# Both SwiGLU output products as 2x2 blocks with seven block products, weight sums by accumulating transfers

### Which function is being tuned?

```python
def _swiglu(h, w_in, w_out):
    gate, up = jnp.split(h @ w_in, 2, axis=-1)     # h 512 x 1024, w_in 1024 x 5632
    return (jax.nn.silu(gate) * up) @ w_out        # w_out 2816 x 1024
...
for i in range(DEPTH):                             # DEPTH = 2
    ...
    x = x + jnp.concatenate([mix, cross], axis=-1) @ w_o[i]
    x = x + _swiglu(_rmsnorm(x, norm2[i]), w_ffn_in[i], w_ffn_out[i])
```

### What does the change do?

The output of a SwiGLU is formed in four pairs of output blocks. Within a pair the hidden features are cut in two halves of 11 blocks, the two output blocks are the two columns, and the tokens are cut in two halves of 256. Each 2x2 by 2x2 block product is done with seven block products (Winograd's form of Strassen's), each of 11 x 3 matmuls with 256 columns, into seven half banks. Three products use plain weight blocks and four use sums of blocks. VectorE forms the sums of hidden blocks (`pair_mixed`) while the hidden features are made. The weight sums are formed in the panel in the ring: GpSimd issues three accumulating transfers from device memory, waits for them, and then issues two that add one part of the panel to two others. So a panel is split in three steps (3, 2 and 2 of its four parts), into two of the three split buffers. ScalarE copies the first finished bank to SBUF, and VectorE combines the products and adds them to the residual. The third SwiGLU-like layer (`ff2_halves`) keeps the old form. GpSimd's sums of squares are cut up and put between the transfers of the panels.

```diff
+        def summed_panel(w_dram, pr, k0, kk):
+            q = kk * P
+            rows_of = lambda hf: slice((hf * FP + k0) * P, (hf * FP + k0 + kk) * P)
+            cols_of = lambda n: slice((2 * pr + n) * P, (2 * pr + n) * P + P)
+            p = panel(*[((lambda s, i=i: s[:, i * q:i * q + q].rearrange("p (k n) -> p k n", k=kk)),
+                         w_dram[rows_of(hf), cols_of(n)].rearrange("(k p) n -> p k n", p=P))
+                        for i, (hf, n) in enumerate(((1, 1), (0, 0), (1, 0), (0, 1)))])
+            plain_u, sum_u = unit(), unit()
+            four = lambda t: t[:, 0:4 * q].rearrange("p (f n) -> p f n", f=4)
+            raw = wring[:, p["slot"], :]
+            views = lambda u, cut: tuple(cut(four(t)) for t in (raw, w_hi[:, u["at"], :], w_lo[:, u["at"], :]))
+            p["plain"], p["summed"] = plain_u, sum_u
+            p["steps"] = []
+            for u, cut, opens, sums in ((plain_u, lambda v: v[:, 0:3, :], True, None),
+                                        (sum_u, lambda v: v[:, 0:4:3, :], True, "first"),
+                                        (sum_u, lambda v: v[:, 1:3, :], False, "second")):
+                st = dict(n=p["n"], slot=p["slot"], level=p["level"], m=len(splits), unit=u, opens=opens, sums=sums,
+                          flat=views(u, cut), nsum=3 * nsummed[0], raw=four(raw))
+                splits.append(st)
+                p["steps"].append(st)
+            nsummed[0] += 1
+            p["until"] = (split_lo, len(splits))
+            p["w"] = lambda u, i, k: tuple(t[:, u["at"], i * q + k * P:i * q + k * P + P] for t in (w_hi, w_lo))
+            return p
...
+        def out_pair(w_dram, pr):
+            ts = [tile("v") for _ in range(2)]
+            ps = [(summed_panel(w_dram, pr, k0, min(4, FP - k0)), k0, min(4, FP - k0)) for k0 in range(0, FP, 4)]
+            b_ = [4, 6, 7, 5] if pr % 2 else [(ts[0].n + i) % NBANK for i in range(4)]
+            return dict(n=pr, ts=ts, ps=ps, banks=[b_[0], b_[3], b_[1], b_[2]])
...
+            def weights_summed(w):
+                st = w["steps"][1]
+                q4, (d_, a_, b_, c_) = st["raw"], w["parts"]
+                done_ = 80 * (st["nsum"] // 3)
+                pool.wait_ge(split_lo, st["m"])
+                for to, (_, src) in ((d_[0], c_), (c_[0], a_), (b_[0], a_)):
+                    nc.gpsimd.dma_start(to, src, accum_op=ALU.add).then_inc(w_sum, 16)
+                pool.wait_ge(w_sum, done_ + 48)
+                for i in (1, 2):
+                    nc.gpsimd.dma_start(q4[:, i, :], q4[:, 0, :], accum_op=ALU.add).then_inc(w_sum, 16)
+            def paired(f):
+                nm, jobs, pairs, l, then = f
+                ws = [w for pr in pairs for w, _, _ in pr["ps"]]
+                sums(nm)
+                weights_summed(ws[0])
+                if f is ffn[1]:
+                    weights_summed(ws[1])
+                    sums(mem2_norm)
+                k = 1
+                for n in range(2 if f is ffn[1] else 1, len(ws)):
+                    weights_summed(ws[n])
+                    if n in (4, 7, 10) and f is ffn[0] or n in (4, 5) and f is ffn[1]:
+                        to = 2 * (n // 3) if n != 5 else 4
+                        sums(then, to, k)
+                        k = max(k, to)
+                sums(then, None, k)
+            paired(ffn[0])
...
+            def paired_sum(f):
+                nm, jobs, pairs, l, then = f
+                for pr in pairs:
+                    ts, ps, (x0, x1, x2, x3) = pr["ts"], pr["ps"], pr["banks"]
+                    if pr["n"] == 2 and f is ffn[1]:
+                        gemm(mem2_jobs[0:1], mem2_norm)
+                        read_out(pe, pairs[1]["ts"][0:1])
+                        row_sums(mem2_norm)
+                        gemm(mem2_jobs[1:], mem2_norm)
+                    if pr["n"] == 2 and f is ffn[0] or pr["n"] == 3:
+                        read_out(pe, pairs[pr["n"] - 2]["ts"][0:1])
+                    if pr["n"] == 3 and f is ffn[1]:
+                        pe.wait_ge(d_root, mem2_norm["r"] + 1)
+                    begun_banks = set()
+                    def product(w, u, i, k0, kk, st, b, hf):
+                        if b not in begun_banks and (pr["n"] == 0 or pr["n"] == 2 and f is ffn[1]):
+                            read_out(pe, [tiles[ts[0].n - NBANK + (b - ts[0].n) % NBANK]])
+                        v = bank[b][:, hf * M:hf * M + M]
+                        for k in range(kk):
+                            wk = w["w"](u, i, k)
+                            for a_, b_ in ((0, 0), (0, 1), (1, 0)):
+                                last = mm(v, wk[a_], pair_in[b_][k0 + k][:, st, :], start=b not in begun_banks,
+                                          stop=(w is ps[-1][0] and k == kk - 1 and a_ == 1), skip_group_check=True)
+                                begun_banks.add(b)
+                        return last
+                    for w, k0, kk in ps:
+                        ends = w is ps[-1][0]
+                        if pr["n"] == 0:
+                            pe.wait_ge(q_lo, l * FP + k0 + kk)
+                        pe.wait_ge(split_lo, w["steps"][0]["m"] + 1)
+                        product(w, w["plain"], 1, k0, kk, 0, x0, 0)
+                        product(w, w["plain"], 2, k0, kk, 1, x2, 0)
+                        product(w, w["plain"], 0, k0, kk, 6, x3, 0).then_inc(panel_read, 1)
+                        pe.wait_ge(split_lo, w["steps"][1]["m"] + 1)
+                        last = product(w, w["summed"], 0, k0, kk, 3, x0, 1)
+                        if ends:
+                            last.then_inc(first_done, 1)
+                        product(w, w["summed"], 3, k0, kk, 4, x1, 1)
+                        pe.wait_ge(split_lo, w["steps"][2]["m"] + 1)
+                        last = product(w, w["summed"], 1, k0, kk, 5, x1, 0)
+                        if ends:
+                            last.then_inc(acc_full, 1)
+                        product(w, w["summed"], 2, k0, kk, 2, x2, 1).then_inc(acc_full if ends else panel_read, 1)
...
                     w = splits[at[0]]
-                    act.wait_ge(landed[w["slot"]], w["level"])
-                    if at[0] >= NSPLIT:
-                        act.wait_ge(*splits[at[0] - NSPLIT]["read"])
-                    A(w_hi[:, at[0] % NSPLIT, 0:w["size"]], wring[:, w["slot"], 0:w["size"]], ACT.Copy).then_inc(split_hi, 1)
+                    raw, hi, _ = w["flat"]
+                    if w["sums"] is None:
+                        act.wait_ge(landed[w["slot"]], w["level"])
+                    else:
+                        act.wait_ge(w_sum, 80 * (w["nsum"] // 3) + (48 if w["sums"] == "first" else 80))
+                    if w["opens"] and w["unit"]["n"] >= NSPLIT:
+                        act.wait_ge(*units[w["unit"]["n"] - NSPLIT]["read"])
+                    A(hi, raw, ACT.Copy).then_inc(split_hi, 1)
                     at[0] += 1
...
+            def pair_high(l, i):
+                act.wait_ge(q_mix, l * FP + i + 1)
+                A(pair_in[0][i], QB[i % 2][:, 0:NSET, :], ACT.Copy).then_inc(q_hi, 1)
...
+                    for i in range(len(pr["ps"])):
+                        split_to(split_next(pairs, pr, i))
+                        if i == 0 and pr["n"] and not (pr["n"] == 2 and f is ffn[1]):
+                            normed(pairs[pr["n"] - 1])
+                    if f is ffn[1] and pr["n"] == 0:
+                        act.wait_ge(d_lo, mem2_norm["c"] + KC)
+                    if pr["n"]:
+                        act.wait_ge(evac_v, pairs[pr["n"] - 1]["ts"][1].order + 1)
+                    act.wait_ge(first_done, 4 * l + pr["n"] + 1)
+                    A(pair_t[:, 0:2, :], sets(bank[pr["banks"][0]][:]), ACT.Copy).then_inc(first_copied, 1)
+                normed(pairs[3])
...
+            def pair_mixed(l, i):
+                b11, b21, b22, t1, t3, t2, t4, b12 = (QB[i % 2][:, j, :] for j in range(8))
+                dve.wait_ge(q_prod, l * FT + 2 * i + 2)
+                V.tensor_tensor(QB[i % 2][:, 3:5, :], QB[i % 2][:, 0:4:2, :], QB[i % 2][:, 7:8, :].broadcast_to([P, 2, M]),
+                                ALU.subtract).then_inc(pair_sum, 1)
+                dve.wait_ge(pair_sum, 2 * (l * FP + i) + 1)
+                V.scalar_tensor_tensor(t2, b22, -1.0, t1, ALU.mult, ALU.subtract).then_inc(pair_sum, 1)
+                dve.wait_ge(pair_sum, 2 * (l * FP + i) + 2)
+                V.scalar_tensor_tensor(t4, t2, -1.0, b21, ALU.mult, ALU.subtract).then_inc(q_mix, 1)
+            def pair_low(l, i):
+                dve.wait_ge(q_hi, l * FP + i + 1)
+                V.tensor_tensor(pair_in[1][i], QB[i % 2][:, 0:NSET, :], pair_in[0][i], ALU.subtract).then_inc(q_lo, 1)
+            def pair_added(l, pr):
+                k = 2 * pr["n"]
+                ts, (x0, x1, x2, x3) = pr["ts"], [sets(bank[b_][:]) for b_ in pr["banks"]]
+                p1, p5, y_, u2, u3, c21, c22 = (pair_t[:, j, :] for j in range(7))
```

(166 more changed lines are left out.)

43 lines of the change are left out of this document (15 added, 28 removed).

### What does the profiler show before the change?

The page is one execution under the profiler, slowest core; times in us unless marked ns, Lnnn a source line. Parts: engine busy times, 40 slices in busy tenths (PEclk is TensorE's granted clock), DMA queues, the critical chain, the costliest instruction groups (busy, mean ns, idle before and its releaser), DMA issues.

```text
span 2199.4 us, 36353 instructions
## 1 busy us (share of the span) xinstructions
PE 2087.7 (95%) x15617; PEld 1133.7 (52%) x15617; DVE 1133.5 (52%) x1744; ACT 830.0 (38%) x1350; POOL 278.4 (13%) x343
## 2 busy tenths in 40 slices
PE   7998899999999999899999999999998989999998
PEld 3666554444444344689844444454565435444444
DVE  4875755454433466665544545334746465655221
ACT  4334764222222665332242223233435335323122
POOL 2321331000001010222210000001012122000000
PEclk9999999999999999999999999999999999999999
DMA  6451003333222312000023332331420021332220
GB/s 153 122 154 39 2 1 101 110 96 104 96 98 89 96 56 77 21 23 4 3 83 109 96 106 98 113 125 58 134 77 20 20 77 57 98 115 96 97 95 38
DMA packets 203843, 173.61 MB, mean 79 GB/s; under 512 B 20416, under 2 KB 179332, under 8 KB 203684
## 3 DMA queue, kind: packets, MB, share of 16 engines
q1 hardware_dynamic: 202778, 170.34, 25.4%
q10 hardware_dynamic: 906, 0.96, 0.2%
HBM read 169.18 MB, written 2.10 MB: 78 GB/s over the span
## 4 chain that ended last, share of the span: by engine, by line
PE 81%; DVE 8%; ACT 6%; issue 4%; POOL 1%; DMA 0%; ACTq 0%; DVEq 0%; SPq 0%; POOLq 0%
PE banks L1145 44%; PE banks L1192 17%; PE banks L1467 5%; PE banks L1246 2%; ACT w_hi L1753 1%; PE banks L1479 1%; PE banks L1266 1%; DVE w_lo L2320 1%; PE banks L1224 1%; PE banks L1655 1%; PE banks L1207 1%; ACT arena L1855 1%; PE banks L1579 1%; PE banks L1305 1%; ACT arena L2154 1%
## 5 line engine op out<-in xcount | busy, mean ns | idle before, releaser
L1145 PE MATMUL banks<-arena,w_hi 128*128 128x512 f16 (+1 forms) x2160 | 628.2, 374 | 8.0 <-DVE arena L2340 3.8
L2320 DVE TENSOR_TENSOR w_lo<-wring,w_hi 128x2048 bf16<-128x2048 f32 (+3 forms) x162 | 357.5, 2208 | 463.5 <-ACT w_hi L1753 461.6
L1753 ACT ACTIVATE w_hi<-wring 128x2048 f16<-128x2048 f32 (+3 forms) x162 | 294.7, 1822 | 436.3 <-PE banks L1192 255.3
L1145 PE MATMUL banks<-arena,w_lo 128*128 128x512 f16 (+1 forms) x1080 | 403.9, 374 | 0.0
L1192 PE MATMUL banks<-arena,w_hi 128*128 128x512 f16 x1216 | 361.6, 379 | 2.2 <-DVE arena L2613 1.1
L1145 PEld LDWEIGHTS banks<-arena,w_hi 128*128 128x128 f16 x2160 | 211.2, 98 | 254.7 <-issue 7.0
L993 POOL TENSOR_TENSOR arena<-arena,ntmp 128x512 f32<-128x512 f32 (+1 forms) x79 | 101.9, 1290 | 1246.9 <-ACT ntmp L1783 1240.6
L1192 PE MATMUL banks<-arena,w_lo 128*128 128x512 f16 x608 | 230.4, 379 | 0.0
L1145 PE MATMUL banks<-h_hi,w_hi 128*128 128x512 f16 (+1 forms) x576 | 219.5, 381 | 6.9 <-DVE w_lo L2320 5.5
L1145 PE MATMUL banks<-h_lo,w_hi 128*128 128x512 bf16 (+1 forms) x576 | 219.2, 381 | 0.0
L1145 PE MATMUL banks<-h_hi,w_lo 128*128 128x512 f16 (+1 forms) x576 | 219.1, 380 | 0.0
(11 more groups left out here) (404 smaller groups left out, 2732.8 us busy)
## 6 DMA issues: line engine op xcount, KB each, us to landing
wring<-in_w_ffn_in SPq DMA_DIRECT2D x88, 512.0 KB, 4.9
wring<-in_w_ff SPq DMA_DIRECT2D x32, 1024.0 KB, 5.1
wring<-in_w_ffn_out SPq DMA_DIRECT2D x20, 1024.0 KB, 4.9
wring<-in_rw_w_in SPq DMA_DIRECT2D x11, 1024.0 KB, 5.1
wring<-in_w_in SPq DMA_DIRECT2D x11, 1024.0 KB, 5.0
wring<-in_nsa_w_in SPq DMA_DIRECT2D x7, 1024.0 KB, 6.6
wring<-in_w_mem_kv SPq DMA_DIRECT2D x4, 1024.0 KB, 5.2
wring<-in_w_o SPq DMA_DIRECT2D x4, 1024.0 KB, 5.0
```

What stands on the lines that cost most here:

```text
L1145: last = mm(v, p[0], p[1], start=(i == 0), stop=(i == len(prods) - 1))
L1753: A(w_hi[:, at[0] % NSPLIT, 0:w["size"]], wring[:, w["slot"], 0:w["size"]], ACT.Copy).then_inc(split_hi, 1)
L2320: V.tensor_tensor(w_lo[:, sl, 0:w["size"]], wring[:, w["slot"], 0:w["size"]], w_hi[:, sl, 0:w["size"]], ALU.subtract).then_inc(split_lo, 1)
```

### How long did it take before?

| | before |
|---|---|
| time, median of 3 | 2202.23 us |
| span of the profiled execution | 2199.4 us |
| TensorE (PE) busy | 2087.7 us, 95% |
| VectorE (DVE) busy | 1133.5 us, 52% |
| ScalarE (ACT) busy | 830.0 us, 38% |
| GpSimd (POOL) busy | 278.4 us, 13% |
| DMA, mean over the span | 79 GB/s |
| chain that ended last: PE | 81% |
| first layer's output product | 595.5 us to 709.5 us |

### Faster or slower?

New time over old: 1.1037, so slower.

The changed kernel takes 2430.92 us (median of 4, 2426.67 to 2434.40) against 2203.59 us for the kernel before: a ratio of 1.1037, 95% interval 1.1015 to 1.1059, 227 us slower. The forecast was 2190 us.

The account below looks back on a forecast made before the run. The prediction took TensorE to bound both output products. From 2202 us it took 26 us of matmul time and added 14 us (12 us of panel stalls, 2 us of tails), giving 2190 us, range 2174 to 2228 us.

Parts of the forecast that it names:

- 12 us of stalls on transfers: In the output products' weight panels: 0.5 us lost per panel, 12 us over 24 panels.
- The gain on TensorE: Both output products: 924 matmuls of 256 columns take 100.9 us instead of 113.8, removing 25.8 us for two layers.
- 2 us for all such tails: Longer tails, added to the forecast time as 2 us.
- The room in the chain: Inside a weight panel: about 16 us, splits take about 5, leaving 10 to 11 us for both accumulating rounds.
- the term of 0.5 us lost per panel: In each weight panel: transfers just about fit the room, so 0.5 us is lost, over 24 panels.
- The price of a transfer: GpSimd's accumulating rounds per panel: 5 to 6 us for three transfers and 4 for two, estimated from plain loads.
- strongest other case: Accumulating transfers at half speed or waiting on GpSimd's issue: 2 us stall per panel, 2224 us; slower by over 0.5%: 0.31.
- the rival: For changed order with plain copies: latency of two GpSimd-issued rounds still sets the period, 2240 us or more; no chance given.

### Why was the prediction wrong?

**Main cause: the weight sums by transfers were put into a chain of splits and waits that runs once per panel, 18.8 us long on the mean, where TensorE needs 8.5 us.** With the transfers left out and everything else kept, the kernel took 2188.8 us instead of 2430.9 us: they and the waits for them cost 242 us, against a gain of 13.6 us that the seven-product form gave (2202.4 to 2188.8 us). The chain was the plain split of a panel, three accumulating transfers (8.4 us on the mean), two more (4.9 us), and the splits of the sums; once per pair VectorE's combining of the finished products stood in it too. That the kernel without transfers comes near the forecast of 2190 us is chance: the forecast counted 12 us of stalls on transfers, and this kernel has none.

**The gain on TensorE: right, and then partly lost.** The forecast took 12.9 us off each output product by the rate of 256-column matmuls, 0.109 us. Without transfers the first product took 101.4 us for a forecast of 100.9 us. But only 13.6 of 25.8 us reached the end. Of the 12.2 us that are missing, 5.9 us are a wait ahead of the second product, where VectorE has to finish the low parts of the hidden sums before it empties the banks that TensorE needs. The forecast had 2 us for all such tails. Another 5.5 us go behind the second product: in the profiles the kernel without transfers leaves it 17.3 us ahead of the kernel before (1489.3 against 1506.5 us) and ends 11.8 us ahead. No run shows the cause of that.

**The room in the chain: the step that failed.** The forecast let the plain split of a panel start as soon as the panel two before it had been read, which left 16 us for the chain and two panels in flight. That is the rule of the buffers. From it came the term of 0.5 us lost per panel, where 10.1 us were lost (242 us over 24 panels). The order on ScalarE and VectorE was not asked: both go through the steps in one fixed order, and the plain step of the next panel stands behind the last summed step of this one. ScalarE waited for transfers there (126.1 us for the first round in the first product, 47.5 us for the second), and the next plain split, which GpSimd needs before it issues anything, waited with it. So the period was the whole chain and not half of it. In the first product's waits no split waited for TensorE, which is the mark that the buffers were not the limit. With only the order of the steps changed to what the forecast had assumed, the kernel took 2321.1 us, 110 us less. That is still 132 us above the kernel without transfers, 5.5 us per panel, so the 0.5 us would have failed with this order too, and the price of the transfers has its part.

**The price of a transfer: too low.** The forecast had 5 to 6 us and 4 us for the two rounds; they took 8.4 and 4.9 us on the mean of the first product. It named the true reason in its strongest other case: accumulating transfers used 7.2 us of the DMA engines per megabyte and plain copies by the same issuer 3.1 us. Plain copies in their place, order untouched, gave 2336.3 us, 95 us less. The second round of two transfers left out gave 2337.4 us, 93 us less. The Trainium skill, DMA: Bandwidth & Descriptors, section Anatomy of one DMA — SWDGE (gpsimd) path, gives 2.0 us plus bytes over 436,000 per transfer. By that, as an estimate from the page, a transfer of 256 KB would take 2.6 us. This case agrees for plain copies inside SBUF (2.6 us to landing, 3.2 us with the order changed as well), less so from device memory (3.8 us), and not for accumulating ones (3.4 and 5.4 us), for which that section has no figure.

**The forecast's strongest other case: right in kind, far too small.** It said that accumulating transfers run at half the speed, with 2 us of stall per panel and 2224 us. Measured were 10.3 us more than TensorE's 8.5 us per panel in the first product. Less than half the speed was there, by the DMA engines' time per megabyte, but it was applied to a chain of which two were thought to run at a time. No case of the forecast had the whole chain as the period, and its range ended at 2228 us.

**Behind the chain stands a second limit.** With the order changed, the DMA engines were busy 88% of a stretch of 120 us in the first product, 63.0% with accumulating, and a panel still took 13.7 us. One product adds 14.4 MB (half of 28.84) and loads 11.5 MB (four parts of a panel for five additions). At 7.3 and 3.5 us per megabyte, as an estimate, that is 146 us even with engines that are never idle, 12.2 us per panel, where the kernel before needs 9.5 us. So even a good order could not have won with these transfers. With the order changed and plain copies together, 2255.3 us, the engines were busy 63% and this limit was gone. Whether it was what set the 13.7 us is not shown: copies also land sooner, and GpSimd, which waits for a panel's first round before it issues anything else, stood 57.8 us for that and hardly ever for a split.

**TensorE's clock fell, but beside the path.** In the changed kernel's first product the granted clock was 0.80 on the mean (0.74 to 0.85 in slices of 20 us), a mix of stretches at 1.2 and at 2.4 GHz, where the engine stood idle in between; in the kernel without transfers, where it hardly stood, it was 1.00 (2.4 GHz). The same matmuls were busy 129.3 us instead of 101.0 us, 28 us more. Yet in the changed kernel's profile no instruction waits for a matmul of the new products, where in the kernel without transfers 41 splits do. The slower matmuls filled time in which TensorE would have waited for weights anyway. What runs behind the last split of a product does count; in the first product that is 2.4 us (820.1 to 822.5 us), most of it at 2.4 GHz. In the two kernels with the changed order, with sums and with copies, splits wait for TensorE again, so there the clock (0.86 and 0.91 in the first product) can have a share, which was not measured.

**Open: the last 67 us,** between 2255.3 us (order changed and plain copies) and 2188.8 us (no transfers). In and right after the first product GpSimd waited 40.1 us for first rounds to land and 30.4 us for squares that the next norm needs, and splits waited 41.3 us for TensorE and 39.8 us for transfers. The time lay in the range that had been set down for the rival, that the latency of two rounds issued by one engine still sets the period. No run took these apart, such as one with the squares taken out from between the transfers.

### What carries over to other kernels?

When two engines pass work through a ring of buffers, write down both rules of when a step may start: which buffer it needs, and what stands in front of it in its engine's own order; a wait for a transfer in that order holds all the steps behind it. If the step behind is the one that lets the next transfer start, the period is the sum of the chain, and free buffers do not shorten it. Put that step ahead of the wait, and price an accumulating transfer by a run of its own before it takes the place of work on an engine that has idle time: here it cost 7.2 us of the DMA engines per megabyte and a plain load 3.5 us.

### What did the runs show of the hardware?

- An accumulating transfer issued by GpSimd used 2.3 times the DMA engines' time of a plain copy of the same bytes by the same issuer (7.2 against 3.1 us per megabyte), in 4.7 times as many packets (41856 against 8960).
- It also keeps GpSimd longer: 1.3 us per issue of the first round (94.5 us for 72), 0.8 us for the copy (54.8 us for 72).
- 256-column matmuls held 0.110 us each over a whole output product (924 in 101.4 us, with their weight loads). Half of what a 512-column one took in the kernel before (528 in 114.0 us) is 0.108 us, so half the width cost next to nothing beyond half the time.
